# The constants ahead of the blocks of x in SyncE's queue, and the order tables that follow from it

**Trace summary.** The page is one execution under the profiler, slowest core; times in us unless marked ns, Lnnn a source line. Parts: engine busy times, 40 slices in busy tenths (PEclk is TensorE's granted clock), DMA queues, the critical chain, the costliest instruction groups (busy, mean ns, idle before and its releaser), DMA issues.

```text
span 1485.9 us, 23808 instructions; the slowest of 8 cores (1470.3 to 1485.9 us)
## 1 busy us (share of the span) xinstructions
PE 1410.5 (95%) x6624; PEld 640.7 (43%) x6624; DVE 1016.9 (68%) x1539; ACT 882.9 (59%) x1313; POOL 293.5 (20%) x552
## 2 busy tenths in 40 slices
PE   0699999989999899999999999999999999999996
PEld 0444444434444344444444444444444444444442
DVE  1467997867678566877578766877668875777514
ACT  2336887855686347883488536883388735873211
POOL 2111122311222011221022211231112211121113
PEclk9999999989999899999999999999999999999998
DMA  9999678978999853466435663457534574335621
GB/s 202 191 183 204 165 161 149 157 200 238 238 201 247 262 197 148 138 206 204 148 144 187 202 212 119 148 171 236 196 118 174 189 221 156 130 142 168 198 74 71
DMA packets 64720, 263.51 MB, mean 177 GB/s; under 512 B 21712, under 2 KB 21840, under 8 KB 45264
## 3 DMA queue, kind: packets, MB, share of 16 engines
q1 hardware_dynamic: 52608, 215.59, 43.3%
q0 software_dynamic: 11408, 44.30, 19.4%
q10 hardware_dynamic: 576, 2.10, 0.5%
HBM read 262.76 MB, written 39.32 MB: 203 GB/s over the span
## 4 chain that ended last, share of the span: by engine, by line
PE 87%; DMA 9%; issue 1%; DVE 1%; ACT 1%; POOL 0%; SPq 0%; DVEq 0%; ACTq 0%; POOLq 0%
PE bank L706 59%; PE bank L805 9%; PE bank L799 7%; PE bank L821 7%; DMA ring_s<-wm 2%; PE bank L776 2%; PE bank L785 2%; DMA cst_s<-cst 2%; DMA wsc<-ring_s 2%; DMA ring_s<-wada 2%; DMA ring_s<-wsc 2%; PE bank L748 1%; PE pst L735 0%; PE bank L816 0%; ACT hT_s L890 0%
## 5 line engine op out<-in xcount | busy, mean ns | idle before, releaser
L706 PE MATMUL bank<-hT_s,ring_s 128*128 128x512 bf16 x4096 | 913.5, 382 | 7.1 <-DMA ring_s<-wsc 5.4
L706 PEld LDWEIGHTS bank<-hT_s,ring_s 128*128 128x128 bf16 x4096 | 402.9, 98 | 498.3 <-issue 37.7
L1142 DVE SCALAR_TENSOR_TENSOR vbuf_s<-rbuf_s,cst_s,vbuf_s 128x512 f32<-128x512 f32 x240 | 180.2, 751 | 92.7 <-ACT rbuf_s L922 74.9
L899 ACT ACTIVATE pbuf_s<-bank 128x512 f32<-128x512 f32 x64 | 38.2, 597 | 197.4 <-PE bank L706 195.3
L805 PE MATMUL bank<-prg_s,ring_s 128*128 128x512 bf16 x640 | 148.7, 379 | 0.0
L1390 POOL TENSOR_TENSOR merged_s<-ubuf_s,gbuf_s 128x512 bf16<-128x512 f32 x64 | 93.5, 1460 | 180.3 <-DVE gbuf_s L1226 175.2
L821 PE MATMUL bank<-wout_s,merged_s 128*128 128x512 bf16 x512 | 118.0, 386 | 0.0
L937 ACT ACTIVATE vbuf_s<-bank,cst_s 128x512 f32<-128x512 f32 x80 | 62.1, 777 | 82.9 <-PE bank L706 79.3
L799 PE MATMUL bank<-pa_s,ring_s 128*128 128x512 bf16 x448 | 106.1, 380 | 0.0
L1197 DVE TENSOR_TENSOR_SCAN trb_s<-ab_s,hst_s,tib_s 128x512 f32<-128x512 f32 x80 | 101.1, 1273 | 0.2 <-DVE tib_s L1187 0.2
L805 PEld LDWEIGHTS bank<-prg_s,ring_s 128*128 128x128 bf16 x640 | 62.7, 98 | 75.6 <-issue 0.6
(11 more groups left out here) (136 smaller groups left out, 1707.8 us busy)
## 6 DMA issues: line engine op xcount, KB each, us to landing
ring_s<-wsc SPq DMA_DIRECT2D x82, 1024.0 KB, 7.0
ring_s<-wsc SPq DMA_DIRECT2D x48, 1088.0 KB, 5.2
xb_s<-x SPq DMA_DIRECT2D x59, 512.0 KB, 6.2
ring_s<-wm POOLq DMA_DIRECT2D x16, 1088.0 KB, 14.3
out<-vbuf_s SPq DMA_DIRECT2D x28, 512.0 KB, 8.2
ring_s<-wall POOLq DMA_DIRECT2D x11, 1024.0 KB, 33.7
wsc<-ring_s SPq DMA_DIRECT2D x9, 1024.0 KB, 11.6
wsc<-ring_s SPq DMA_DIRECT2D x8, 1088.0 KB, 10.9
```

The lines of the kernel that those rows point to most:

```text
L706: ins = e.matmul(bk[:, :], lhsT=ws[:, o:o + 128], rhs=hT[i % 2][:, kc, :], start=(kc == 0), stop=(kc == 7))
L1142: e.scalar_tensor_tensor(out=v_, in0=rb_[:, t:t + TT], scalar=cst[:, C_RGW + 4 * j + t:C_RGW + 4 * j + t + 1], in1=v_, op0=ALU.mult, op1=A ...
```

**Timings so far.**

| what | value |
|---|---|
| time, three runs | 1475.75 us median (1472.7 to 1718.52) |
| profiled execution: time and span | 1487.48 us, 1485.9 us (core 7) |
| spans of the eight cores in it | 1470.3 to 1485.9 us |
| TensorE busy (matmul) | 1410.5 us, 95% |
| VectorE, ScalarE, GpSimd busy | 1016.9, 882.9, 293.5 us |
| landing of `cst`, from issue | 29.3 us |
| landing of `ct`, from issue | 32.4 us |
| TensorE busy 0 to 40 us, 40 to 54 us, 54 to 70 us | 0, 7.97, 13.08 us |
| share of the DMA engines in the same | 0.95, 1.02, 0.89 |

**Computes.**

```python
mod = silu(c) @ w_ada + b_ada
shift, scale, gate = jnp.split(mod, 3, axis=-1)
h = _rmsnorm(x, g_norm) * (1.0 + scale[:, None, :]) + shift[:, None, :]
z = h @ w_in                                   # 8704 columns
sc_b, sc_c, sc_v, sc_g, rg_v, rg_g, m_a, m_b = jnp.split(z, split_idx, axis=-1)
u = _causal_dwconv(sc_c * sc_v, sc_conv_w, sc_conv_b)
y_a = (sc_b * u * silu(sc_g)) @ sc_w_out
v = _causal_dwconv(rg_v, rg_conv_w, rg_conv_b)
y_b = (_rg_lru(v, ..., rg_lambda) * silu(rg_g)) @ rg_w_out
merged = sigmoid(m_a + b_a) * y_a + sigmoid(m_b + b_b) * y_b
out = _rmsnorm(x + gate[:, None, :] * (merged @ w_out), g_final)
```

**Modification.** SyncE's queue takes the two constants first, then the four blocks of x. On ScalarE the three functions on constants come ahead of all sums of squares. VectorE takes `c_silu`, `prm_half` and `c_copies` ahead of the first `x`, `soft_plus` after it, and the first shift and scale and the first application on `hT` between the normalisations of the second row block. GpSimd issues one cast load between the two sets of four reciprocal roots. The strings are cut here behind their changed start; the rest of each is the same.

```diff
 ORDERS = {
     "ACT": (
-        "1xxxxxxx3x24hhhhhhhcghucug
+        "1324xxxxxxxxhhhhhhhcghucug
...
     "DVE": (
-        "01xnxnxn4xnxxnnxnx235nddhhhhdhhdhphgubapugbapu
+        "01423x5nxnxnxdxnxnhxnxnndhhhdhhdhphgubapugbapu
...
     "POOL": (
-        "wwww1wwrhxrxxxxxxxwwwwwkwhhkwhhk
+        "wwww1wwrhrxxxxwxxxxwwwwkwhhkwhhk
...
     "SP": (
-        "xxxxcssssssssssrrxxrxrr
+        "cxxxxssssssssssrrxxrxrr
...
```

More of the change, by code:

```diff
@@ L77 @@
     "ACT": (
-        "1xxxxxxx3x24hhhhhhhcghucugcugcugvrsvrwscwugcugcugvrstiewcfugvrstiewvrstifwcqguvrestiecffqguvsrtiwcefwguvrstiewcfqguvrsti"
+        "1324xxxxxxxxhhhhhhhcghucugcugcugvrsvrwscwugcugcugvrstiewcfugvrstiewvrstifwcqguvrestiecffqguvsrtiwcefwguvrstiewcfqguvrsti"
         "ecwfguvrstiecfwqgutietfeifsqvrsvrabswvrabwwtievrsfwtievrfsqabtiwefvrsawbtievrfsqwtiaebfvrstiewfqvrsawbtixexfvrsawbtiefqt"
@@ L89 @@
     "DVE": (
-        "01xnxnxn4xnxxnnxnx235nddhhhhdhhdhphgubapugbapugbapugbavsvsccpugbapugbapugbavsicpugbavsicvsicpmmzgouzbsovpaimmzgusbvpoczg"
+        "01423x5nxnxnxdxnxnhxnxnndhhhdhhdhphgubapugbapugbapugbavsvsccpugbapugbapugbavsicpugbavsicvsicpmmzgouzbsovpaimmzgusbvpoczg"
         "uobvsaccpiaimmzguvbsocpaguzbivsoipcammzgouibzaiosmmzvszoovsvycYccivsyYcivsmmzzyocYiovscivsymYzcomizovsyciYmmzvsoczyoxiYn"
@@ L102 @@
     "POOL": (
-        "wwww1wwrhxrxxxxxxxwwwwwkwhhkwkhhkwsrswrkhhkwkhhsrkwswrsrkhzshzrkzsrkhzhsrkzshrkwhzsrkwzhzszrszsrwrmwwsrmsrzzwmsrsrwwmzzw"
+        "wwww1wwrhrxxxxwxxxxwwwwkwhhkwkhhkwsrswrkhhkwkhhsrkwswrsrkhzshzrkzsrkhzhsrkzshrkwhzsrkwzhzszrszsrwrmwwsrmsrzzwmsrsrwwmzzw"
         "srwmszrzxwmxwsrmzzxxzzwmkhokohowosrsrwmsrwsrmsrzwzmsrsrwmzzwsrwmszrzxmxsrwmzzwxmxkwzzhkhkhokohkhokohkhkhsrsrmsrsrmsrzzms"
@@ L109 @@
     "SP": (
-        "xxxxcssssssssssrrxxrxrrxxrrgrxxxrxosxoxoxorssrsrsssrxrxsxxsrrsrxoxsorrxoxrorrrrrrrrrrrrxrxrtxxrrrxroxroxroxrorrrrrrrrrrr"
+        "cxxxxssssssssssrrxxrxrrxxrrgrxxxrxosxoxoxorssrsrsssrxrxsxxsrrsrxoxsorrxoxrorrrrrrrrrrrrxrxrtxxrrrxroxroxroxrorrrrrrrrrrr"
         "rxrxrtxxrrrxroxroxroxrorrrrrrrrrrrrxrxrtxxrrrxroxroxroxrorrrrrrrrrrrrxrxrtxxrrrxroxroxroxrorrrrrrrrrrrrrrrrrxroxroxroxro"
```

**After the run.** About level: a run takes 0.34% less time than it did.

The changed kernel takes 1470.96 us (median of 14 runs) against 1476.21 us for the kernel before (14 runs): ratio 0.9966, 95% interval 0.9956 to 0.9975. That is 5.1 us, within 2%.

The account below looks back on a forecast made before the run. The prediction took the landing of the last modulation weights near 55 us to bound the start of TensorE's long run: 6 us earlier, 4 us kept after later weight waits, giving about 1471 us, between 1463 and 1480.

Parts of the forecast that it names:

- the first 70 us decide: Opening before TensorE's long run at 69.62 us: savings there can reach the end unless a later wait takes them back.
- the constants move by 28 us: Opening: constants first in the queue move 28 us, ending VectorE's wait for them, which lasted until 33.22 us.
- the start by only 6 us: Start of TensorE's long run: moves by 61.3 - 55 = 6 us, limited by weights.
- weights that land near 55 us: Last modulation piece, queued between two short-convolution pieces: the fourth modulation group must wait for it at about 55 us.
- start near 46 us: The 24 chunked matmuls, before at 54.29 us: can start near 46 us and end near 53.
- the predicted limit: Fourth modulation group, before at 61.3 us: must wait for its own weights at about 55 us.
- The price of the x blocks: Queue in the opening: with the constants first, the x blocks are issued about 1 us later.
- part of the 6 us is waited out at later weights: TensorE's later waits for reloaded weights, 7.1 and 5.4 us, take back part of the 6 us; 4 us kept.
- VectorE's parameter work should be over early: Opening: with constants first, VectorE's work on parameters should be over before the x blocks are normalised.

**Why the prediction was right, and which of its steps were not.**

The main cause of the measured 5 us is that TensorE's long run of projections, the stretch from which on it is busy nearly throughout, starts 5.6 us earlier (62.9 instead of 68.5 us, mean of the cores). Some 3.3 us of that come from VectorE's order: 16 small operations (`c_copies`), 3.3 us in all, no longer stand between the first modulation matmul and the shift and scale that the transposed blocks wait for. The rest, 2.3 us, comes from the constants, which land at about 7 instead of 33 us, together with the other table changes, which let ScalarE and VectorE use them at once. Three runs show it. With that VectorE work alone moved behind the third modulation sum in the kernel before, the long run started 3.4 us earlier and the kernel took 1471.46 against 1475.23 us. With it alone put back in the changed kernel, only 2.4 us of start and 1.7 us of time were left. With the queue alone changed the long run started 1.8 us later than before.

Point by point:

- That the first 70 us decide, and that what is saved ahead of the long run can reach the end, was right (though TensorE had not "almost nothing to do" there: it was busy 21 of the last 30 us). In the kernel before with the queue alone changed, the tables alone, the VectorE work alone, and in the changed kernel whole and with that work put back, the long run started 1.8 us later, 6.3 later, 3.4 earlier, 5.6 earlier and 2.4 earlier; the time moved by +2.3, +7.2, -3.8, -5.1 and -1.7 us.
- The prediction let the constants move by 28 us (VectorE had them 26 us earlier) and the start by only 6 us: the last of the four modulation groups, small matmuls that make shift and scale, would have to wait for weights that land near 55 us. The size came out, the wait did not. That group moved from 60.4 to 54.6 us, but in the changed kernel it had no wait for its weights on seven of the eight cores. It stood behind the first 24 chunked matmuls of the first projection. The prediction let these start near 46 us, with the landing of their weights; they started at 48.1 us, since x was late. With the constants on ScalarE's queue instead, x came 9 us earlier, they did start at 45.6 us, and then the modulation weights held the group until 54.1 us. So the predicted limit exists, half a microsecond behind the one that acted; taking x away as the limit moved the long run by 0.6 us.
- The price of the x blocks was mis-sized: "about 1 us later" was the issue; the fourth sum of squares, which needs the fourth block, started 3.9 us later (32.3 instead of 28.4 us).
- The step that part of the 6 us is waited out at later weights, so that 4 are kept, failed in size: those waits were 12.7 us before and 12.4 us after, and 5.1 of 5.6 us arrived. It is nearer the mark when the start comes earlier still: with x early and the last modulation wait taken away it came 7.5 us earlier than before, and only 3.6 us of time were gained (2.1 to 6.5 by the interval). A new wait for a cast piece at about 110 us took 1.5 us of that; where the rest went is not shown.
- That VectorE's parameter work should be over early was right, but the prediction did not see that one part of it, standing in the way of the first shift and scale, was worth more than half of the gain and needed no earlier constants.

That the time of 1471 us was hit so closely is luck. The working gives 1475.75 - 4 = 1471.75 us, stated as about 1471, and its two errors went against each other: a start of 6 instead of 5.6 us, and 2 us of it given back instead of 0.5.

What stays open: where the time goes when the start comes earlier than in the changed kernel, beyond the one new wait; and how the 2.3 us divide among the constants and the other table changes.

**What to carry to other kernels.**

When a small transfer lands late and everything seems to wait for it, follow the chain past it before touching the queue: here the queue alone gained nothing, the tables alone started TensorE's long run 6.3 us later, and one letter in one engine's fixed order was worth 3.4 us of start and 3.8 us of time. With engines that run fixed orders, look between the end of a matmul and its first reader for work that nobody waits for yet, and move it into idle time. And ask what lands next: here two limits lay half a microsecond apart, and removing the one in sight moved the start by 0.6 us.

**What the runs showed of the hardware that was not expected.**

The place of 92 KB of constants decided which of two queues got its x first. In the kernel before (core 7) the first three blocks on SyncE's queue landed 14.3 us after issue and the four on ScalarE's 16.3 us (medians). With the constants first on SyncE's queue its x was issued 0.9 us later (1.98 instead of 1.07 us), and landed much later. The issues of the changed kernel to 70 us, core 2 (KB each, median us from issue to landing):

```profile
wout_s<-x ACTq DMA_DIRECT2D x4, 512.0 KB, 12.2
xb_s<-x SPq DMA_DIRECT2D x3, 512.0 KB, 20.5
```

The same with the constants first on ScalarE's queue, core 4:

```profile
wout_s<-x ACTq DMA_DIRECT2D x4, 512.0 KB, 22.6
xb_s<-x SPq DMA_DIRECT2D x3, 512.0 KB, 7.9
```

So the queue that began with the constants fell behind the other by 8 to 15 us, on all eight cores alike (by 8.1 to 9.3 us in the changed kernel, 13.7 to 15.3 us with the constants on ScalarE's queue). The Trainium skill, "DMA: Bandwidth & Descriptors", section "Queues, rings and completion order", says that each DMA engine takes turns between the queues that have work, a packet at a time. By that alone two queues of blocks of the same size should advance about side by side; these medians do not agree, and no run here shows why.

TensorE did not begin its long run at full clock on every core. In the profiled execution of the changed kernel the first 32 of its matmuls took 8.75 us on core 2 and 7.07 us on the seven others. The granted clock of core 2 was 1.00 of full from 62 to 64 us, where the engine was busy 0.07 us waiting for transposed blocks, 0.66 from 64 to 66 us, 0.50 from 66 to 68 us (the lower of its two levels, 1.2 GHz), and 0.99 from 68 to 70 us. On core 0, busy 0.15 us from 62 to 64 us, it was 1.00 in all four stretches; no run here shows what made the difference. In five of the experiments one to three cores took 8.6 to 8.8 us for the same matmuls.
